# Expert layers with the tokens as stationary operand: 192-row passes of a 128-row head and a 64-row tail, and five buffers for the convolution states

**Profiler page.** The page is one execution under the profiler, slowest core; times in us unless marked ns, Lnnn a source line. Parts: engine busy times, 40 slices in busy tenths (PEclk is TensorE's granted clock), DMA queues, the critical chain, the costliest instruction groups (busy, mean ns, idle before and its releaser), DMA issues.

```text
span 2151.4 us, 36050 instructions
## 1 busy us (share of the span) xinstructions
PE 1966.9 (91%) x13764; PEld 1751.9 (81%) x13764; DVE 1173.1 (55%) x1891; ACT 809.7 (38%) x1474; POOL 550.5 (26%) x601
## 2 busy tenths in 40 slices
PE   7999789889999999999898799895999999999993
PEld 6999688858899999998645644675999999999992
DVE  3788455571433333342345499223776776676674
ACT  3577352231322212220124133124555555555552
POOL 0220101000033023100200244003563473464362
PEclk9999898968999999999898699897999999999996
DMA  8321300151232524042701378208986886796673
GB/s 215 106 76 40 91 1 5 30 160 50 60 96 68 133 69 123 26 119 71 286 1 40 147 292 320 64 1 247 280 240 209 250 262 201 246 283 197 218 237 132
DMA packets 323794, 306.01 MB, mean 142 GB/s; under 512 B 20557, under 2 KB 306656, under 8 KB 319552
## 3 DMA queue, kind: packets, MB, share of 16 engines
q1 hardware_dynamic: 305044, 225.73, 35.9%
q0 software_dynamic: 18640, 78.72, 10.7%
HBM read 276.42 MB, written 28.14 MB: 142 GB/s over the span
## 4 chain that ended last, share of the span: by engine, by line
PE 61%; issue 22%; DVE 8%; POOL 4%; ACT 2%; DMA 2%; POOLq 0%; ACTq 0%; DVEq 0%; SPq 0%
PE bank L1519 16%; PE bank L1515 8%; PE bank L593 6%; PE bank L667 3%; PE bank L669 3%; PE bank L671 3%; PE bank L1514 2%; POOL actL L2917 2%; DVE arena L2127 2%; PE bank L933 1%; PE bank L945 1%; POOL actH L2914 1%; PE bank L1423 1%; PE bank L1309 1%; PE bank L1308 1%
## 5 line engine op out<-in xcount | busy, mean ns | idle before, releaser
L1519 PE MATMUL bank<-eh,ex_high 128*128 128x352 f32 x1232 | 353.1, 356 | 0.0
L1515 PE MATMUL bank<-eh,gu_pair_low 128*128 128x176 f32 x1408 | 319.7, 248 | 0.0
L1515 PEld LDWEIGHTS bank<-eh,gu_pair_low 128*128 128x128 f32 x1408 | 265.4, 192 | 0.0
L2301 DVE TENSOR_TENSOR gu_pair_low<-gu_pair,ex_high 128x1024 fp32r<-128x1024 f32 x176 | 216.6, 1235 | 49.2 <-ACT ex_high L2795 49.2
L1519 PEld LDWEIGHTS bank<-eh,ex_high 128*128 128x128 f32 x1232 | 233.4, 189 | 0.0
L671 PE MATMUL bank<-hH,w_low 128*128 128x260 f32 x1104 | 222.5, 283 | 0.0
L2795 ACT ACTIVATE ex_high<-gu_pair 128x1024 fp32r<-128x1024 f32 x176 | 179.0, 1049 | 34.0 <-DMA gu_pair<-in_we_up 22.4
L1519 PE MATMUL bank<-eact,ex_high 128*128 128x352 f32 x640 | 180.3, 355 | 0.0
L671 PEld LDWEIGHTS bank<-hH,w_low 128*128 128x128 f32 x1104 | 170.4, 189 | 0.0
L1515 PE MATMUL bank<-eact,down_pair_low 128*128 128x176 f32 x704 | 162.7, 246 | 0.0
L2367 ACT ACTIVATE arena<-bank 128x512 f32<-128x512 f32 (+4 forms) x176 | 76.6, 453 | 208.9 <-PE bank L933 36.5
(11 more groups left out here) (525 smaller groups left out, 4046.1 us busy)
## 6 DMA issues: line engine op xcount, KB each, us to landing
down_pair<-in_we_down SPq DMA_DIRECT2D x32, 1408.0 KB, 13.5
gu_pair<-in_we_gate SPq DMA_DIRECT2D x40, 1024.0 KB, 9.3
gu_pair<-in_we_up SPq DMA_DIRECT2D x40, 1024.0 KB, 8.0
w_ring<-in_w_in_a SPq DMA_DIRECT2D x26, 512.0 KB, 3.9
w_ring<-in_w_gate SPq DMA_DIRECT2D x22, 512.0 KB, 3.8
w_ring<-in_w_up SPq DMA_DIRECT2D x22, 512.0 KB, 3.9
arena<-in_w_down SPq DMA_DIRECT2D x16, 704.0 KB, 5.4
slots<-arena POOLq DMA_DIRECT2D x4, 2560.0 KB, 19.0
```

What stands on the lines that cost most here:

```text
L1515: mm = pe.matmul(out[:, 0:SLOTS], low, x[:, 0, :], start=False, stop=False)
L1519: mm = pe.matmul(out[:, 0:2 * SLOTS], top, x.rearrange("p a b -> p (a b)"), start=False, stop=last)
L2301: dve.tensor_tensor(low, raw_block, top.bitcast(F32), ALU.subtract).then_inc(split, 1)
```

**Old kernel.**

| What | Before |
|---|---|
| TensorE busy | 1966.9 us, 91% of the span |
| VectorE busy | 1173.1 us, 55% |
| ScalarE busy | 809.7 us, 38% |
| GpSimd busy | 550.5 us, 26% |
| first matmul of the experts starts | 1486.48 us |
| the last two transposes of the results start | 2114.14 us (two take 0.43; between matmuls two take 0.22) |
| 1590 to 1690 us: TensorE, VectorE, ScalarE, GpSimd busy | 97.70, 72.83, 56.46, 57.85 us |
| 1590 to 1690 us: granted TensorE clock, memory traffic | 1.00, 255 GB/s |
| waits of TensorE from 1350 us on | 19.8 us once for the first rows, 8.1 for results to turn (8 times), 6.5 for the tokens' lower parts (8 times) |
| last writes of rows at the end | 3.08 us, from 2115.71 us |

**Reference program.**

```python
def swiglu(h, wg, wu, wd):
    return (jax.nn.silu(h @ wg) * (h @ wu)) @ wd

def moe(h, w_router, wg, wu, wd):
    probs = jax.nn.softmax((h @ w_router).astype(F32), -1)
    top_p, top_i = lax.top_k(probs, TOP_K)             # 2 of 8 experts
    top_p = top_p / jnp.sum(top_p, -1, keepdims=True)
    ...
    for e in range(N_EXPERTS):                          # 1024 -> 1408 -> 1024
        out = out + gates[..., e:e + 1] * swiglu(h, wg[e], wu[e], wd[e])
    return out
```

**Change tried.** A pass has 192 slots, 128 in a head and 64 in a tail. The tokens are now the stationary operand and the weights move, up to 512 columns at a time, in units of two 128-row blocks of a span of gate or up columns (spans of 512, 512 and 384), or one 128-row block of all 1024 down columns. The head has three matmuls per block (upper by upper, upper by lower, lower by upper). The tail's upper and lower parts stand side by side in one stationary block of 128 (`both`), which takes the upper and the lower weights, so that upper and lower rows come out on different halves of the partitions; ScalarE moves one half down (`gate_shift`, `up_shift`, `y_shift`) and VectorE adds them. Rows now come out with tokens on the partitions; the product of gate and up is turned by TensorE before the second product (`turn_group`), and the results are not turned. GpSimd only starts transfers. The weights come through one ring of 11 slots of 512 KB, and the loads take rows of 512, 384 or 1024 columns where they took 256. The states of the convolution have five buffers, which lie in `hT`, and what waited for their transfers now waits at the first write to `hT`.

```diff
-SLOTS = 176
+SLOTS = 192
+TAIL = SLOTS - P
+SPANS = [(0, 512), (512, 1024), (1024, FE)]
+GATED = len(SPANS) * KT
+UNITS = GATED + FB
+EX_HIGH = 7
+EX_AHEAD = 5
+TURNS = [("act", 0), ("act", 2), ("act", 4), ("act", 6), ("x", 0), ("act", 8), ("act", 10), ("x", 2), ("x", 4), ("x", 6)]
+TURN_AFTER = [9, 11, 17, 19, 23, 25, 27, 29, 31, 33]
...
-            def expert_product(out, low, top, x, first, last, slot_used):
-
-                if first:
-                    pe.matmul(out[:, 0:2 * SLOTS], top, x.rearrange("p a b -> p (a b)"), start=True, stop=False)
-                mm = pe.matmul(out[:, 0:SLOTS], low, x[:, 0, :], start=False, stop=False)
...
-                if not first:
-                    mm = pe.matmul(out[:, 0:2 * SLOTS], top, x.rearrange("p a b -> p (a b)"), start=False, stop=last)
...
+            def turn_rows(b, head, tail, at, n):
+
+                for i in range(n):
+                    c = slice((at + i) * P, (at + i + 1) * P)
+                    pe.transpose(b[:, i * SLOTS:i * SLOTS + P], head[:, c], ident)
+                    mm = pe.transpose(b[:, i * SLOTS + P:(i + 1) * SLOTS], tail[0:TAIL, c], ident[0:TAIL, 0:TAIL])
+                return mm
...
+            def expert_products(outs, low, top, x, first, last, slot_used=None, last_free=None):
+
+                xh, xl, both = x[:, 0:P], x[:, 2 * P:3 * P], x[:, P:2 * P]
+                for (head, tail), (lo, hi) in outs:
+                    pe.matmul(head[:, 0:hi - lo], xh, top[:, lo:hi], start=first, stop=False)
+                    pe.matmul(head[:, 0:hi - lo], xh, low[:, lo:hi], start=False, stop=False)
+                    pe.matmul(head[:, 0:hi - lo], xl, top[:, lo:hi], start=False, stop=last)
...
+                    mm = pe.matmul(tail[:, 0:hi - lo], both, low[:, lo:hi], start=first, stop=False)
...
+                    mm = pe.matmul(tail[:, 0:hi - lo], both, top[:, lo:hi], start=False, stop=last)
...
+                    for u in range(UNITS):
+                        if u < GATED:
+                            gated_unit(u)
+                        else:
+                            down_unit(u - GATED)
+                        if u in TURN_AFTER:
+                            turn_group(TURN_AFTER.index(u))
...
+            def results(p):
+
+                dve.wait_ge(high_free, p * UNITS + EX_HIGH)
+                rows_out_free(p)
+                dve.tensor_copy(head_y[:, 512:D], bank[6]).then_inc(bank_free[6], 1)
+                for i, b in enumerate((7, 3)):
+                    dve.wait_ge(shifted, p * 8 + i + 1)
+                    dve.tensor_tensor(tail_y[0:TAIL, i * 512:(i + 1) * 512], y_shift[0:TAIL, i, :], bank[b][0:TAIL, :], ALU.add)\
+                       .then_inc(bank_free[b], 1)
...
             for g in range(5):
                 n = min(4, QKV - 4 * g) * P
-                if g >= 2:
-                    act.wait_ge(co_out[g % 2], 32 * (g // 2))
                 b = filled(act, ("cn", g))
-                act.activation(cout[0:11, g % 2, 0:n], b[0:11, 0:n], ACT.Copy).then_inc(free(("cn", g)), 1)
+                act.activation(cout[0:11, g, 0:n], b[0:11, 0:n], ACT.Copy).then_inc(free(("cn", g)), 1)
...
-                    if h == 0:
-                        act.wait_ge(co_out[0], 96)
-                        act.wait_ge(co_out[1], 64)
-                    else:
+                    if h:
...
+                        if c == 0 and h == 0:
+                            dve.wait_ge(co_out, 160)
                         dve.tensor_copy(hT[:, h, cc], b[:, 0:P]).then_inc(free(("o", h, c)), 1)
...
+                    for b in (5, 6):
+                        pool.wait_ge(bank_free[b], p + (f0[b] + 1))
+                    pool.dma_start(head_rows(p), head_y).then_inc(rows_out, 16)
+                    pool.wait_ge(bank_free[7], p + (f0[7] + 1))
+                    pool.wait_ge(bank_free[3], p * per[3] + f0[3] + per[3])
+                    pool.dma_start(tail_rows(p), tail_y[0:TAIL]).then_inc(rows_out, 16)
```

**Outcome.** New time over old: 1.041, so slower.

The kernel takes 2244.2 us (median of 4, 2240.71 to 2245.98) against 2155.27: a ratio of 1.041 (95% interval 1.039 to 1.042), so it is slower by 4%, 68 us beyond the upper end of the range.

The account below looks back on a forecast made before the run. The prediction took TensorE's instruction stream to bound the expert stage. It summed 2156 + 6 (experts) + 2 (end) - 13 (convolution states) = 2151, lowered to 2149 us for possibly cheaper long matmuls; 8 in 10 between 2129 and 2176.

Parts of the forecast that it names:

- the pass: Expert stage: a pass takes 79 to 80 us against 78.4, so the experts lose about 5 to 8 us in all.
- about 1 us of waits: Expert pass: TensorE waits about 1 us a pass, where the kernel before had 2 to 3 us.
- way to slower: Expert matmuls: cost above streaming grows with columns, 1 us more stalls where passes meet; 84 a pass, 2190; slower 0.27.
- The transposes: Expert pass on TensorE: 38 transposes take 4.1 us, where the kernel before had 32 at 0.11 us each.
- The matmuls: Expert pass on TensorE: 350 matmuls, each 0.010 to 0.012 us above streaming, take 73.9 to 74.6 us.
- The convolution states: Chain at 232 to 249 us: five buffers remove the waits for small output transfers, 13 us gained.
- The end: After the last matmul: all 768 KB of the last rows go out only then, losing 2 to 3 us.

**Why the prediction was wrong.**

The prediction was 2149 us, between 2129 and 2176, and the kernel took 2244.2. What it failed in is the pass: it counted 79 to 80 us, and a pass takes 91.

**The main cause: weights could not be fetched across passes.** The prediction allowed about 1 us of waits a pass, on the ground that the weights read stay the same and ScalarE and VectorE have slack; even its way to slower had only 1 us more of stalls where passes meet. That step failed. A pass has 35 weight units, the ring has 11 slots, and each pass starts again at slot 0, so that the first unit of a pass needs the slot that unit 33 of the pass before holds, the second last. At the end of the first pass that load was issued at 1557.58 us, 3.2 us before the last matmul of the pass was through, and the memory had moved nothing for some 12 us before. TensorE then waited 4.04 us for the first lower part, and its granted clock was at 0.50 for about twelve matmuls more, at 0.43 us each instead of 0.23 us, 2.4 us lost. The kernel before had its gate and up weights in other slots than its down weights and fetched them while the down product ran; between its first two passes TensorE stood 1.10 us for the last results to turn and 0.43 us before the first product, and its trace shows no wait for weights after the first pass began. With two slots of their own for the last two units, and the last turns a few units earlier so that ScalarE could start on the next weights, the waits between passes and the half clock were gone, a pass took 84.7 us, and the kernel 2195.47 us instead of 2244.2: 49 us, 55% of what the change had lost against the kernel before. The two slots alone gave 22 us (2222.18), because ScalarE's last turned group and its table load still held the first weights for 1.8 us, and behind six of these seven waits the clock still fell.

**The transposes were mis-sized.** The sum had 38 transposes a pass at 0.11 us each, 4.1 us, from the kernel before, whose transposes came in runs of one shape. Here 128x128 and 64x64 transposes alternate, at 0.20 to 0.26 us each, and a group of four costs 0.98 us with the delay of the matmul behind it; nine groups of four and one of two (0.51 us) make 9.3 us a pass. When the tail's transposes took the full 128x128 shape, they went at 0.11 us, a group cost 0.44 us, and the kernel became 34 us faster (2248.45 to 2214.49, both with a ring of 7 weight slots and the last turns earlier), while TensorE's waits inside the passes stayed as they were (39.4 and 40.7 us). The Trainium skill, TensorEngine Tiling (Array Packing), Key Properties, states that a change of the tiling mode drains TensorE; if a 64-row transpose beside a 128-row one is such a change, 0.2 against 0.11 us agrees with it, but no run here shows in which mode they ran, or what a run of 64x64 transposes alone would cost.

**The matmuls were nearly right.** The sum had 73.9 to 74.6 us for 270 matmuls of 512 columns and 80 of 384; at 0.227 and 0.173 us they take 75.1. The strongest way to slower named in the prediction, a cost above streaming that grows with the columns (0.236 us for 512), did not come: it is 0.013 us at both widths. The Trainium skill, TensorE: Matmul & The Clock Gate, Wait — 56ns, not 53.3ns?, gives 215.7 ns from start to start for 512 columns back to back; here, with a weight load for every matmul, the trace has 0.227 us, and the measurement decides. The pairs of the kernel before took 264 times 0.274 us, 72.3 us a pass. So even with no waits and with turns of one shape (4.2 us) a pass would take about 79.5 us, an estimate from these rows, and no less than the 78.4 of before: by this estimate nothing in the expert part was there to win. The prediction itself had seen a small loss there, though its own terms (79.0 to 79.7 us a pass against 78.4) make 5 to 10 us in all and not 5 to 8.

**The convolution states were right.** The count was 13 us; the decay part starts 12.8 us earlier, and the kernel before with this part alone took 2141.28 us beside 2157.95 (ratio 0.992, 0.990 to 0.994).

**The end was sized a little too small.** The sum had 2 to 3 us more behind the last matmul. From the start of the experts' last matmul to the end of the span it is 41.9 us (from 2201.30), before it was 38.3 (from 2113.09): 3.6 us more.

Together, a pass of the change: 75.1 us of matmuls, 9.3 of turns, 4.2 of wait and 2.4 of half clock make 91.0, the average of the eight passes. The kernel before had 78.4. From the first matmul of the experts to their last it takes 727.3 us instead of 626.6, 100.7 more; less the 12.5 by which the experts start earlier, plus 3.6 at the end, is 91.8, and the spans differ by 91.8. Of the some 11.5 us by which a pass exceeds the forecast, the waits and the half clock make 5.6 (6.6 less the 1 that was allowed) and the transposes 5.2.

A repair that only looked at the collision was worse than the change: with a ring of 7 slots, which divides 35, the wait between passes fell to 1.8 us, but the reach of the prefetch fell to 7 units, ScalarE stood up to 5 us before weights that were not there, and the gating that comes after them in its program was late; 2266.24 us.

**What to carry to other kernels.**

When separate buffers become one ring, write down for the first load of the next iteration which use must end before it may start; a ring whose length does not divide the count of its units can give the first unit the slot of nearly the last one, and here the slack of ScalarE and VectorE did not help against that. Before shortening a ring to cure that, count what its reach hides, and what stands behind a late load in the program of the engine that takes it. And cost small matmuls by rows of the same sequence of shapes, not of the same size alone.

**What was not expected of the hardware.**

A transpose cost 0.11 us in a run of 128x128 ones between long matmuls and 0.2 us where 128x128 and 64x64 ones took turns, and in the second case the next long matmul came another 0.11 us late.

A wait of 1.8 us had two outcomes, within one kernel too. With two slots of their own for the last two units, the granted clock fell to 0.50 behind six of the seven waits of 1.8 us between passes, was back within about 4 us, and about 1.6 us were lost each time; behind the other, of 1.80 us ahead of the matmul at 1828.21, it stayed at 1.00. With the ring of 7 slots it stayed at 1.00 behind five of seven such waits (from 1560 to 1574 us, for one) and fell behind two. No run shows what tells them apart; a forecast for the two slots that counted on the clock staying up (2210 us) missed by 12 us.
